# Summing the SSM's rotated-back state inside PSUM: four products and four matmuls in place of two combines and two matmuls

## The diff under test

The four products of the back rotation are written as bf16 into the halves of A_ and B_, one of them with its sign turned, and four matmuls, two with each weight tile, sum them in psY. `hre` and `him` are not written any more. In last tiles the last state is computed from six one-column instructions of its own, through a small tile `hlt`.

```diff
+    hlt = P.sbt('hlt', [128, 2, 4]); ...
...
-                steps.append(lambda: P.tt(A_, cs_, C_, ALU.mult))
-                steps.append(lambda: P.tt(B_, sn_, D_, ALU.mult))
-
-                def s_hre():
-                    P.tt(hre[:, u, :], A_, B_, ALU.subtract)
+                Ab = A_.bitcast(BF16)
+                Bb = B_.bitcast(BF16)
+                p1, p2, p3, p4 = Ab[:, 0:TP], Ab[:, TP:2 * TP], Bb[:, 0:TP], Bb[:, TP:2 * TP]
+
+                def s_hl():
                     if last:
-                        P.tt(hl[:, sc, 0:1], A_[:, TP - 1:TP], B_[:, TP - 1:TP], ALU.subtract)
-                steps.append(s_hre)
-                steps.append(lambda: P.tt(A_, cs_, D_, ALU.mult))
-                steps.append(lambda: P.tt(B_, sn_, C_, ALU.mult))
-
-                def s_him():
-                    P.tt(him[:, u, :], A_, B_, ALU.add)
-                    if last:
-                        P.tt(hl[:, sc, 1:2], A_[:, TP - 1:TP], B_[:, TP - 1:TP], ALU.add)
-                steps.append(s_him)
+                        e_ = slice(TP - 1, TP)
+                        P.tt(hlt[:, ci, 0:1], cs_[:, e_], C_[:, e_], ALU.mult)
+                        P.tt(hlt[:, ci, 1:2], sn_[:, e_], D_[:, e_], ALU.mult)
+                        P.tt(hl[:, sc, 0:1], hlt[:, ci, 0:1], hlt[:, ci, 1:2], ALU.subtract)
+                        P.tt(hlt[:, ci, 2:3], cs_[:, e_], D_[:, e_], ALU.mult)
+                        P.tt(hlt[:, ci, 3:4], sn_[:, e_], C_[:, e_], ALU.mult)
+                        P.tt(hl[:, sc, 1:2], hlt[:, ci, 2:3], hlt[:, ci, 3:4], ALU.add)
+                steps.append(s_hl)
+                steps.append(lambda: P.tt(p1, cs_, C_, ALU.mult))
+                steps.append(lambda: P.stt(p2, D_, -1.0, sn_, ALU.mult, ALU.mult))
+                steps.append(lambda: P.tt(p3, cs_, D_, ALU.mult))
+                steps.append(lambda: P.tt(p4, sn_, C_, ALU.mult))
 
                 def s_cmm():
-                    P.mm(psY[:, 0:TP], CT_re[:, sc, :], hre[:, u, :], m == 0, False)
-                    P.mm(psY[:, 0:TP], CT_imn[:, sc, :], him[:, u, :], False, m == 3)
+                    P.mm(psY[:, 0:TP], CT_re[:, sc, :], p1, m == 0, False)
+                    P.mm(psY[:, 0:TP], CT_re[:, sc, :], p2, False, False)
+                    P.mm(psY[:, 0:TP], CT_imn[:, sc, :], p3, False, False)
+                    P.mm(psY[:, 0:TP], CT_imn[:, sc, :], p4, False, m == 3)
```

More of the change, by code:

```diff
@@ L413, in build @@
     otok = P.sbt('otok', [128, 512])
-    halfpi = P.sbt('halfpi', [128, 1]); ctmp = P.sbt('ctmp', [128, 16]); ctmpi = P.sbt('ctmpi', [128, 16], I32)
+    hlt = P.sbt('hlt', [128, 2, 4]); halfpi = P.sbt('halfpi', [128, 1]); ctmp = P.sbt('ctmp', [128, 16]); ctmpi = P.sbt('ctmpi', [128, 16], I32)
     arena_sz = (nc.sbuf_bytes_remaining - 64) // 64 * 64
```

## The program it belongs to

```python
def _s5(u, h0_re, h0_im, a_re, a_im, log_dt, b_re, b_im, c_re, c_im, d, w_glu):
    ...
    drive = jnp.einsum("gpc,btgc->btgp", b_bar, uf.astype(jnp.complex64))
    ...
    _, h = lax.associative_scan(_lin_combine, (decay, drive), axis=1)
    cm = lax.complex(c_re.astype(f32), c_im.astype(f32))
    y = jnp.einsum("gcp,btgp->btgc", cm, h).real + d.astype(f32).reshape(SSM_GROUPS, SSM_CH) * uf
    y = jax.nn.gelu(y.reshape(bsz, t, W_C)).astype(u.dtype)
    y = y * jax.nn.sigmoid(y @ w_glu)
    h_last = h[:, -1]
    return y, h_last.real.astype(h0_re.dtype), h_last.imag.astype(h0_re.dtype)
```

## Where the time went without the edit

| what | value |
|---|---|
| time, median of 2 runs | 12657.19 us (12614.36 to 12700.01) |
| the profiled execution's own time, and its span | 12514.32 us, 12512.8 us |
| PE busy, PEld busy | 6216.8 us (50%), 2934.2 us (23%) |
| DVE busy | 6078.7 us (49%), 10905 instructions |
| ACT busy | 2799.8 us (22%) |
| chain that ended last | PE 41%, DVE 21%, issue 19%, ACT 13%, DMA 6% |
| median span, mean granted TensorE clock of die 0 | 12382.1 us, 0.690 |
| median span, mean granted TensorE clock of die 1 | 12499.2 us, 0.676 |

### One profiled run, no edit

The page is one execution under the profiler, slowest core; times in us unless marked ns, Lnnn a source line. Parts: engine busy times, 40 slices in busy tenths (PEclk is TensorE's granted clock), DMA queues, the critical chain, the costliest instruction groups (busy, mean ns, idle before and its releaser), DMA issues.

```text
span 12512.8 us, 109312 instructions; the slowest of 8 cores (12367.2 to 12512.8 us)
## 1 busy us (share of the span) xinstructions
PE 6216.8 (50%) x31975; PEld 2934.2 (23%) x32426; DVE 6078.7 (49%) x10905; ACT 2799.8 (22%) x6001; POOL 1099.4 (9%) x1257
## 2 busy tenths in 40 slices
PE   4363636445527272742643635365264554627427
PEld 3121212222203030321321212133131221303313
DVE  1646464345373737336346464633725546372363
ACT  1222222222122222221122222222212222221211
POOL 0010101000101010100110101010010010101001
PEclk6676767657658585855866768665576665757557
DMA  4262626214618180801743535350082442527005
GB/s 86 28 80 28 80 28 78 32 15 54 86 15 93 14 94 13 100 10 15 93 58 42 66 41 68 39 70 14 13 107 33 59 56 37 73 28 93 2 15 75
DMA packets 1364664, 635.13 MB, mean 51 GB/s; under 512 B 555901, under 2 KB 1352997, under 8 KB 1363890
## 3 DMA queue, kind: packets, MB, share of 16 engines
q0 software_dynamic: 1324608, 584.04, 39.4%
q1 hardware_dynamic: 39474, 44.08, 1.2%
HBM read 1200.78 MB, written 20.77 MB: 98 GB/s over the span
## 4 chain that ended last, share of the span: by engine, by line
PE 41%; DVE 21%; issue 19%; ACT 13%; DMA 6%; DVEq 0%; ACTq 0%; SPq 0%; POOL 0%; POOLq 0%; another core or an unknown queue 0%
PE ps L253 39%; DVE pl L272 7%; ACT pbuf L269 4%; PE ps L256 2%; ACT L269 2%; DMA wbuf<-w_ada 2%; DMA wbuf<-w_ffn_out 2%; DVE mtmp L272 1%; ACT tb_c L269 1%; DVE pl L288 1%; ACT h L269 1%; DVE rb L299 1%; DVE pn L272 1%; ACT sig L269 1%; DVE ntmp L272 1%
## 5 line engine op out<-in xcount | busy, mean ns | idle before, releaser
L253 PE MATMUL ps<-h,wbuf 128*128 128x512 bf16 (+1 forms) x12728 | 2673.8, 364 | 712.5 <-ACT h L269 286.1
L253 PEld LDWEIGHTS ps<-h,wbuf 128*128 128x128 bf16 x12960 | 1128.5, 102 | 2253.0 <-issue 1477.1
L253 PE MATMUL ps<-hre,CT_re 128*128 128x512 bf16 x236 | 142.9, 606 | 2710.1 <-DVE hre L272 2100.7
L250 POOL DMA_DIRECT2D wbuf<-w_in x368 | 325.0, 891 | 7972.0 <-PE ps L253 7967.6
L272 DVE TENSOR_TENSOR hid<-sa,ps 128x512 bf16<-128x512 f32 (+1 forms) x352 | 248.0, 704 | 1126.2 <-PE ps L253 1109.8
L256 PE MATMUL ps<-identb,pn 128*128 128x128 bf16 (+1 forms) x1536 | 221.0, 264 | 1108.5 <-DVE pn L272 1100.8
L253 PE MATMUL ps<-hid,wbuf 128*128 128x512 bf16 (+1 forms) x3444 | 692.1, 363 | 60.1 <-DMA wbuf<-w_ffn_out 53.1
L269 ACT ACT_TABLE_LOAD x242 | 310.5, 1283 | 1808.0 <-DVE ysm L272 655.0
L253 PEld LDWEIGHTS ps<-hre,CT_re 128*128 128x128 bf16 x256 | 27.5, 108 | 2909.8 <-issue 2909.8
L269 ACT ACTIVATE pbuf<-ps,smal 4x132 f32<-4x132 f32 (+1 forms) x1024 | 426.9, 417 | 850.0 <-DVE smal L272 777.5
L305 DVE TENSOR_TENSOR_SCAN pl<-c_rho,gcar,pl 128x512 f32<-128x512 f32 x512 | 615.6, 1268 | 0.0
(11 more groups left out here) (273 smaller groups left out, 11030.7 us busy)
## 6 DMA issues: line engine op xcount, KB each, us to landing
wbuf<-w_ffn_in POOLq DMA_DIRECT2D x352, 512.0 KB, 7.8
wbuf<-w_in POOLq DMA_DIRECT2D x208, 512.0 KB, 6.4
wbuf<-w_ffn_out POOLq DMA_DIRECT2D x128, 704.0 KB, 9.6
wbuf<-w_ada POOLq DMA_DIRECT2D x48, 1024.0 KB, 16.9
wbuf<-w_in POOLq DMA_DIRECT2D x32, 1024.0 KB, 9.4
wbuf<-w_out POOLq DMA_DIRECT2D x32, 1024.0 KB, 9.1
wbuf<-w_branch_a POOLq DMA_DIRECT2D x64, 256.0 KB, 7.3
wbuf<-w_in POOLq DMA_DIRECT2D x128, 128.0 KB, 5.2
```

The source lines that it names most:

```text
L250: return self.op(q, lambda e: e.dma_start(out=out, in_=in_, **kw), [out], [in_], dma=True, out=is_out)
L253: return self.op('pe', lambda e: e.matmul(out, lhsT, rhs, start=start, stop=stop), [out], [lhsT, rhs])
```

## Measured

New time over old: 1.0662, so slower.

| | before | after |
|---|---|---|
| median | 12641.89 us (10 runs) | 13472.22 us (11 runs) |
| ratio, with its 95% interval | | 1.0662 (1.0578 to 1.0747) |
| profiled execution, and its span | 12514.32 us, 12512.8 us | 13405.01 us, 13403.5 us |

A forecast was written before the change was run, and what follows sets the result against it. VectorE was taken to bound the SSM stage, where the change acts. Combines saved 307 us, less 22, 90, 48 and 31 for added costs: 116 us less, 0.9%, so 12540 us, range 12420 to 12640 us.

The forecast's parts named there:

- the combines: SSM stage, VectorE: the instructions writing hre and him go, four per pair of chains, saving 2.40 us per pair, 307 us.
- one product in another form: SSM stage, VectorE: one product becomes a scalar_tensor_tensor, costing up to 0.17 us more per pair, 22 us.
- the last state: Last tiles' 32 pairs: twelve one-column instructions replace four, costing about 3 us per pair, some 90 us.
- the psY reader's longer wait: End of a j: the wait of 1.10 us grows by about 0.75 us behind remaining matmuls, 48 us over 64.
- the gap between two pairs: Within a j: ScalarE's write to the second chain's A_ waits for matmuls; gap 0.42 us becomes 0.9, 31 us over 64.
- All use one small tile and so wait for each other: Last tiles: the twelve one-column instructions run dependently, each starting 0.28 us after its predecessor; about 3 us per pair.
- VectorE's combines lie on the path to the end: SSM stage: VectorE works almost without pause while TensorE mostly waits, so shed VectorE work shortens the kernel; combines 307 us.
- The way to a slower kernel that was named: SSM stage: a pair's eight matmuls all remain after its last product, 3.4 us on 128 pairs, 430 us; about 12890 us.
- The chance of 0.04 for slower: Whole kernel: the probability given to a result slower by over 2%, against 0.89 for within 2%.

## Looking back

### Why the prediction was wrong

The forecast was 12540 us, no change within 2%; the kernel after took 13472 us. The main cause is not in the four matmuls. The new 32-byte tile moved nearly every working buffer by half a block of the kernel's own dependency tracker, and neighbouring buffers began to wait for each other. The kernel before with nothing but an unused 32-byte tile added took 13608.79 us, where the kernel before took 12607.15 beside it (ratio 1.0813). The changed kernel with 32 unused bytes more, so that the buffers start on the 64-byte grid again, took 12439.14 us (ratio 0.9877); below it is called the kernel on the grid. And the changed kernel with its buffers left where they were, but the tracker's blocks counted from the buffers' start, took 12606.10 us, level with before.

- The step that failed is the sum, which took its list of terms as complete: 307 us less for the combines, and back 22 us for one product in another form, 90 for the last state, 48 for the psY reader's longer wait and 31 for the gap between two pairs. The new tile entered it only by its use, through "All use one small tile and so wait for each other", and not by its size. The term that was missing is about 930 us (13472 less 12540); added alone, the 32 bytes cost 1002 us (13608.79 - 12607.15). The diff showed the allocation, and the 64-byte blocks were named in the description of the kernel; what was not asked is whether an address that everything rests on had moved.
- That VectorE's combines lie on the path to the end was right: in the kernel on the grid a pair of chains took 23.58 us where it had taken 25.09 (medians of the distance between the first scans of two pairs of a j, outside last tiles).
- The terms, read in the kernel on the grid: two scalar_tensor_tensor of the new form took 1.28 us, no more than two products, so the 22 us for them were nothing. The last state's twelve instructions took 2.95 us per pair (forecast about 3); last-tile pairs show them as 3.10 us (26.68 against 23.58), less 0.21 us that they had cost before, so 92 us over 32 pairs (forecast 90). The psY reader's wait became 2.02 us, not 1.85: 59 us over 64 instead of 48. The gap between two pairs became 1.40 us, not 0.9: 63 us instead of 31. So 307 - 92 - 59 - 63 is 93 us less. The forecast of 116 came near this partly by luck, as the 22 us too many and the 43 us too few are errors of opposite sign. The SSM chains as a whole went from 4066.0 to 3978.7 us on core 6, 87 us less, and 103 us less in the medians of the eight cores. The sum was sound for what it listed.
- The measured gain of the kernel on the grid, 168 us in the medians, is larger than that, and the rest is clock. The first half of the FFN, where no instruction differs, took 1316 us instead of 1402 on core 6, whose mean granted clock was 0.697 instead of 0.675. But on cores 0 to 3 before, which were never granted 0.81, it took 1314 to 1315 us already. Between cores that were never granted 0.81 the whole gain is 62 us.
- The way to a slower kernel that was named, all eight matmuls of a pair open after its last product, did not come about: in the kernel on the grid, which has all these matmuls, the psY reader's wait grew by 0.92 us, not by 3.4, and the kernel was not slower. The chance of 0.04 for slower covered the wrong danger.
- The loss was mostly outside the stage looked at. Of 891 us between the two profiled executions 338 lay in the SSM chains, and 553 in stages whose code is the same, 254 of these in the attention, where a block of queries took 20.91 us instead of 17.18. In the chains the false waits cost more than the 338 us show, since the change gains there: 425 us on core 6 (4404.0 less 3978.7, the same change in both).

### What to carry to other kernels

When a change adds or resizes a buffer, work out what moves behind it, and against which grid: a helper that tracks dependencies in blocks sees two buffers as one where they share a block. Allocate so that each buffer, and each half that another engine uses on its own, starts on that grid. When a kernel gets slower, look first for the earliest stage that is late; if it lies ahead of everything that was edited, the cause is global. And test an added allocation alone: here an unused tile of 32 bytes cost 1002 us by itself, which separated the cause from the change.

### What the runs showed of the hardware

- VectorE itself did not mind addresses 32 bytes off a multiple of 64. The scan's median was 1260 ns in the kernel with its buffers 32 bytes off and the tracker's blocks moved to match, 1255 ns with the same instructions and waits and the buffers on multiples of 64, and 1265 ns in the kernel before, on multiples of 64 too. The Trainium skill, page "SBUF — State Buffer", section "Operand start alignment", asks only that an operand start at a multiple of its element size, and says of its own measurements that they timed nothing; these kernels, whose operands keep to that, supply a time.
- A scalar_tensor_tensor of two f32 tiles of 512 columns into bf16 took 681 ns in the median, as much as a plain product (681 ns), where the form with a bf16 operand and a scalar from SBUF took 751 ns (all in the changed kernel with its buffers on the grid).
- The changed kernel with its buffers on the grid, and with the tracker's blocks moved instead, has the same instructions and waits and yet differed by 1.3% (12439.14 and 12606.10 us), with VectorE's pairs the same to 0.03 us (medians 23.58 and 23.61 us). TensorE's granted clock, 0.70 and 0.66 on average in the profiled executions, made the difference: on all eight cores of the one it was never 0.81 but only 0.50 or 1.0 (1.2 or 2.4 GHz), and on those of the other it was 0.81 for 2445 to 3089 us. Effects of about 1% need the clocks beside the times.
